# Hybrid decoder layer on eight cores: pairs of squares added on GpSimd, finer waits, paired output blocks, another list of steps

**Profile.** One profiled execution on the slowest core, in us unless ns is written; L12 is line 12 of the kernel. 1 busy time (PEld: TensorE's weight loads), 2 busy tenths in 40 slices (PEclk: granted clock), 3 DMA queues, 4 the chain that ended last, 5 costly groups with the idle time before them and its releaser, 6 DMA issues.

```text
span 2041.3 us, 29415 instructions; the slowest of 8 cores (2020.4 to 2041.3 us)
## 1 busy us (share of the span) xinstructions
PE 1751.7 (86%) x9340; PEld 817.4 (40%) x9340; DVE 1399.4 (69%) x2257; ACT 1036.6 (51%) x1636; POOL 399.9 (20%) x485
## 2 busy tenths in 40 slices
PE   2947585679879999999998999999898999999995
PEld 0723133234434344444543453444443444444442
DVE  6686369664757768866877697867786678565433
ACT  7545365554355554655456546554565455443322
POOL 0202122052122231114012401231121212120100
PEclk7869897789889999999999999999999999999998
DMA  8737886469898656556544754474555654453352
GB/s 190 169 125 153 187 243 197 118 161 263 215 221 233 229 189 204 183 202 214 197 173 170 249 211 170 171 238 181 182 181 194 210 198 165 167 184 140 128 171 77
DMA packets 84663, 380.36 MB, mean 186 GB/s; under 512 B 10272, under 2 KB 22816, under 8 KB 50080
## 3 DMA queue, kind: packets, MB, share of 16 engines
q1 hardware_dynamic: 71328, 336.78, 48.0%
q0 software_dynamic: 13184, 41.70, 11.7%
HBM read 330.99 MB, written 70.25 MB: 197 GB/s over the span
## 4 chain that ended last, share of the span: by engine, by line
PE 54%; DVE 20%; issue 8%; DMA 8%; ACT 7%; POOL 2%; DVEq 1%; SPq 0%; ACTq 0%; POOLq 0%
PE bank L487 25%; PE bank L704 11%; PE bank L681 5%; PE bank L637 3%; PE bank L369 2%; DVE R L980 2%; POOL UG L1701 2%; DMA sc_a<-ST 2%; DVE R L975 1%; DMA R<-sc_z 1%; DVE xc L991 1%; ACT R L1405 1%; DMA UG<-U 1%; DVE R__62_104 L1018 1%; PE bank L536 1%
## 5 line engine op out<-in xcount | busy, mean ns | idle before, releaser
L487 PE MATMUL bank<-h2b,ring 128*128 128x512 bf16 x2048 | 458.4, 381 | 28.3 <-ACT rl L1610 14.3
L704 PE MATMUL bank<-ffb,ring 128*128 128x512 bf16 x2048 | 454.6, 380 | 6.4 <-DVE ffb L1238 3.6
L1714 POOL TENSOR_SCALAR R<-R,vecs 128x512 f32<-128x512 f32 x192 | 239.7, 1259 | 705.5 <-ACT h2b L1405 382.6
L487 PEld LDWEIGHTS bank<-h2b,ring 128*128 128x128 bf16 x2048 | 198.9, 98 | 271.0 <-issue 42.1
L704 PEld LDWEIGHTS bank<-ffb,ring 128*128 128x128 bf16 x2048 | 199.5, 98 | 247.6 <-issue 11.8
L1238 DVE TENSOR_TENSOR ffb<-rl 128x512 bf16<-128x512 f32 x256 | 173.1, 695 | 167.4 <-ACT rl L1610 166.5
L1610 ACT ACTIVATE rl<-bank 128x512 f32<-128x512 f32 x256 | 147.5, 592 | 161.0 <-PE bank L487 134.3
L487 PE MATMUL bank<-hb,ring 128*128 128x512 bf16 x768 | 172.8, 382 | 30.6 <-ACT hb L1405 24.1
L1177 DVE SCALAR_TENSOR_TENSOR R<-R,bank 128x512 f32<-128x512 f32 x128 | 85.3, 684 | 92.4 <-PE bank L681 52.2
L1701 POOL DMA_DIRECT2D UG<-U x128 | 70.8, 562 | 322.8 <-ACT U L1459 319.9
L1555 ACT ACTIVATE bb<-R 128x1024 bf16<-128x1024 f32 x64 | 67.3, 1053 | 130.8 <-DVE R L1177 130.7
(11 more groups left out here) (257 smaller groups left out, 2656.1 us busy)
## 6 DMA issues: line engine op xcount, KB each, us to landing
ring<-bf_ff1a SPq DMA_DIRECT2D x28, 1024.0 KB, 5.3
ring<-bf_ff2a SPq DMA_DIRECT2D x28, 1024.0 KB, 5.6
ring<-bf_ff1b SPq DMA_DIRECT2D x28, 1024.0 KB, 6.5
ring<-bf_ff2b SPq DMA_DIRECT2D x28, 1024.0 KB, 6.0
ring<-sc_c SPq DMA_DIRECT2D x28, 896.0 KB, 5.5
ring<-bf_in SPq DMA_DIRECT2D x21, 1024.0 KB, 6.8
xt<-xT SPq DMA_DIRECT2D x16, 1024.0 KB, 7.6
sc_z<-xt SPq DMA_DIRECT2D x8, 2048.0 KB, 12.6
```

Of the source, the lines that this page charges most:

```text
L487: ins = PE.matmul(b[:], w[:, m % 4, kt, :], rhs(kt), start=kt == 0, stop=kt == 7)
L704: ins = PE.matmul(b[:], w[:, m % 2, kt, :], ffb[:, kt, :], start=kt == 0, stop=kt == 15)
L1714: POOL.tensor_scalar(out=r[:, kt, :], in0=r[:, kt, :], scalar1=vc(gname, kt), scalar2=vc(bname, kt), op0=ALU.mult, op1=ALU.add).then_inc(S ...
```

**Starting point.**

- median of 3 runs: 2044.32 us (2041.71 to 2286.92)
- profiled execution: 2042.35 us
- its span, slowest core (2 of 0 to 7): 2041.3 us
- TensorE busy: 1751.7 us (86%), 9340 matmuls
- VectorE busy: 1399.4 us (69%)
- ScalarE busy: 1036.6 us (51%)
- GpSimd busy: 399.9 us (20%)
- chain that ended last: PE 54%, DVE 20%, issue 8%, DMA 8%, ACT 7%, POOL 2%

**Task.**

```python
h = layer_norm(x, ln_in_g, ln_in_b)
z = h @ w_in                      # 1024 -> 1536: S5 input, RG-LRU input, gate
y = concat(rms_norm(s5(z)), rms_norm(rglru(z)))
h = layer_norm(ALPHA * h + y @ w_mix_out, ln1)
h = layer_norm(ALPHA * h + cross_attention(h, layer_norm(mem)), ln2)
h = layer_norm(ALPHA * h + square(relu(h @ w_ff1)) @ w_ff2, ln3)

def layer_norm(x, g, b):
    mu = mean(x); var = mean(square(x - mu))
    return (x - mu) * rsqrt(var + 1e-5) * g + b
```

**Modification.** The squares of a norm are kept in f32, two tile pairs at a time (one pair in the last norm), in small buffers where eight bf16 tiles stood before. GpSimd adds the two tiles of a pair into one bf16 tile, and TensorE sums four such tiles instead of eight. The norm of the memory (`m_`) keeps its eight squares. The square of a pair waits until the pair that used its buffer before has been added; ScalarE's square of the input covers two tiles instead of four. `dve_norm` centres and scales by two tiles instead of four, and TensorE and ScalarE wait for single pieces: each affine for its two tiles, each sum of a norm for its pair, and the first two output blocks of a linear layer, of the scores, of the attention output and of each second feed-forward matmul are computed side by side (`pe_two`), with a wait before each input tile. `ORDER` is another list over the same steps; it is left out here. Also left out: the new buffers' places, and the same wait counts elsewhere. The first scores are paired in the way of `pe_two`. `yxb`, `ba` and `E` keep the sums of tile pairs, and the upper halves of `ba` and `E` now take the sums of squares of the middle norms.

```diff
...
@@ -213,15 +214,18 @@
     ar.at = at_xm
     P = [ar.new(f"P{i}", [128, 4, 2, MEM], BF16) for i in range(2)]
     ar.at = at_ysq
-    ysq = ar.new("ysq", [128, 8, NT], BF16)
+    y_sq2 = ar.new("y_sq2", [128, 2, NT], F32)
+    y_sp = ar.new("y_sp", [128, 4, NT], BF16)
     ar.at = at_xt
     xc = ar.new("xc", [128, 4, NT], F32)
     l_y32 = ar.new("l_y32", [128, 4, NT], F32)
     ar.at = at_hb
     g_y32 = ar.new("g_y32", [128, 4, NT], F32)
+    ar.at = at_ug
+    n_sq2 = ar.new("n_sq2", [128, 4, NT], F32)
     ar.at = at_hb
     n_xb = ar.new("n_xb", [128, 4, NT], BF16)
-    n_sq = UG
+    n_sp = hb[:, 4:8]
     U = UG[:, 0:4]
     GG = UG[:, 4:8]
     l_sq4 = GG
@@ -359,14 +363,17 @@
 
 
 
-    def stats(f, k, bm, bq, xb, nxb, sq, nsq):
-        PE.wait_ge(S[f + "xb"], nxb)
+    def stats(f, k, bm, bq, xb, nxb, sq, nsq, px, ps, tiles_sq=4):
+
         for i in range(4):
+            if i * px % 4 == 0:
+                PE.wait_ge(S[f + "xb"], nxb - px + 1 + i * px // 4)
             ins = PE.matmul(bm[:], ones_ln[:], xb[:, i, :], start=i == 0, stop=i == 3)
         ins.then_inc(S[f + "pm"], 1)
-        PE.wait_ge(S[f + "sq"], nsq)
-        for i in range(8):
-            ins = PE.matmul(bq[:], ones_ln[:], sq[:, i, :], start=i == 0, stop=i == 7)
+        for i in range(tiles_sq):
+            if i * ps % tiles_sq == 0:
+                PE.wait_ge(S[f + ("sq" if tiles_sq == 8 else "sp")], nsq - ps + 1 + i * ps // tiles_sq)
+            ins = PE.matmul(bq[:], ones_ln[:], sq[:, i, :], start=i == 0, stop=i == tiles_sq - 1)
         ins.then_inc(S[f + "pq"], 1)
 
     def pe_program():
...
@@ -477,9 +484,27 @@
                     yield
         yield
 
-    def pe_linear(banks, key, name, rhs, mm, ev, n0):
+    def pe_two(banks, keys, ev, n0, lhs, rhs, last, sem, n_sem, mm):
+
+        b0 = claim(banks, keys[0], ev, n0 + 1)
+        b1 = claim(banks, keys[1], ev, n0 + 2)
+        for kt in range(last):
+            PE.wait_ge(S[sem], n_sem + kt + 1)
+            i0 = PE.matmul(b0[:], lhs(0, kt), rhs(kt), start=kt == 0, stop=kt == last - 1)
+            i1 = PE.matmul(b1[:], lhs(1, kt), rhs(kt), start=kt == 0, stop=kt == last - 1)
+        i0.then_inc(S[mm], 1)
+        i1.then_inc(S[mm], 1)
+
+    def pe_linear(banks, key, name, rhs, mm, ev, n0, sem=None, n_sem=0):
 
         for m in range(W32[name].shape[0] * 4):
+            if m < 2 and sem is not None:
+                if m == 0:
+                    w = ring_take(name, 0, mm, n0 + 4)[:].rearrange("p (g kt c) -> p g kt c", g=4, kt=8)
+                    pe_two(banks, ((*key, 0), (*key, 1)), ev, n0, lambda i, kt: w[:, i, kt, :], rhs, 8, sem, n_sem, mm)
+                else:
+                    yield
+                continue
             if m % 4 == 0:
                 w = ring_take(name, m // 4, mm, n0 + m + 4)[:].rearrange("p (g kt c) -> p g kt c", g=4, kt=8)
             b = claim(banks, (*key, m), ev, n0 + m + 1)
@@ -559,13 +584,12 @@
             PE.wait_ge(S["consts"], 1)
         bm = claim(BF, ("nm", n), "n_mean", 2 * (n + 1))
         bq = claim(BF, ("nq", n), "n_var", n + 1)
-        stats("n_", n, bm, bq, n_xb, n + 1, n_sq, 2 * (n + 1))
+        stats("n_", n, bm, bq, n_xb, 2 * (n + 1), n_sp, 4 * (n + 1), 2, 4)
         yield
 
         for _ in range(4):
             yield
-        PE.wait_ge(S["n_aff"], 8 * (n + 1))
-        yield from pe_linear(BF, ("in", n), "in", lambda kt: hb[:, kt, :], "in_mm", "in_ev", 12 * n)
+        yield from pe_linear(BF, ("in", n), "in", lambda kt: hb[:, kt, :], "in_mm", "in_ev", 12 * n, "n_aff", 8 * n)
 
         yield
         yield
...
@@ -666,16 +702,20 @@
         yield
         for _ in range(4):
             yield
-        PE.wait_ge(S["x_aff"], 16 * n + 8)
         yield from pe_scores(n)
         yield
         for hd in range(4):
             pe_probs(n, hd)
             yield
-        PE.wait_ge(S["pt"], 8 * (n + 1))
         for m in range(8):
             if m % 4 == 0:
                 w = ring_take("o", 2 * (n // 4) + m // 4, "o_mm", 8 * n + m + 4)[:].rearrange("p (kt c) -> p kt c", kt=8)
+            if m < 2:
+                if m == 0:
+                    pe_two(BX, (("o", n, 0), ("o", n, 1)), "o_ev", 8 * n, lambda i, kt: w[:, kt, 128 * i:128 * i + 128],
+                           lambda kt: E[:, kt, :], 8, "pt", 8 * n, "o_mm")
+                    yield
+                continue
             b = claim(BX, ("o", n, m), "o_ev", 8 * n + m + 1)
             for kt in range(8):
                 ins = PE.matmul(b[:], w[:, kt, 128 * (m % 4):128 * (m % 4) + 128], E[:, kt, :], start=kt == 0, stop=kt == 7)
@@ -689,16 +729,18 @@
 
     def pe_y(n):
         for hf in range(2):
-            if hf == 0:
-                PE.wait_ge(S["x_aff"], 16 * n + 16)
             yield from pe_linear(BY, ("f1", n, hf), "ff1" + "ab"[hf], lambda kt: h2b[:, kt, :], "ff1_mm", "relu",
-                                 32 * n + 16 * hf)
+                                 32 * n + 16 * hf, None if hf else "x_aff", 16 * n + 8)
             for m in range(8):
                 u = 16 * n + 8 * hf + m
                 if m % 2 == 0:
                     w = ring_take("ff2" + "ab"[hf], m // 2, "ff2_mm", u + 2)[:].rearrange("p (g kt c) -> p g kt c", g=2, kt=16)
-                if m == 0:
-                    PE.wait_ge(S["ffb"], 32 * n + 16 * (hf + 1))
+                if m < 2:
+                    if m == 0:
+                        pe_two(BY, (("f2", n, hf, 0), ("f2", n, hf, 1)), "ff2_ev", u, lambda i, kt: w[:, i, kt, :],
+                               lambda kt: ffb[:, kt, :], 16, "ffb", 32 * n + 16 * hf, "ff2_mm")
+                    yield
+                    continue
                 b = claim(BY, ("f2", n, hf, m), "ff2_ev", u + 1)
                 for kt in range(16):
                     ins = PE.matmul(b[:], w[:, m % 2, kt, :], ffb[:, kt, :], start=kt == 0, stop=kt == 15)
...
@@ -970,16 +1012,30 @@
         DVE.wait_ge(S[f + "pq"], k + 1)
         DVE.scalar_tensor_tensor(out=t[:], in0=bq[:], scalar=LN_EPS, in1=t[:], op0=ALU.add,
                                  op1=ALU.subtract).then_inc(S[f + "var"], 1)
-        for h in range(2):
-            rh = r[:, 4 * h:4 * h + 4, :]
-            centred = dve_own.mark(DVE.tensor_tensor(out=rh, in0=rh, in1=mean[:].unsqueeze(1).to_broadcast([128, 4, NT]),
-                                                     op=ALU.subtract))
-            yield
-            DVE.wait_ge(S[f + "rstd"], k + 1)
+        def centre(h):
+            rh = r[:, 2 * h:2 * h + 2, :]
+            return dve_own.mark(DVE.tensor_tensor(out=rh, in0=rh, in1=mean[:].unsqueeze(1).to_broadcast([128, 2, NT]),
+                                                  op=ALU.subtract))
+
+        def scale(h, centred):
+            rh = r[:, 2 * h:2 * h + 2, :]
             DVE.wait_ge(*centred)
-            DVE.tensor_tensor(out=rh, in0=rh, in1=t[:].unsqueeze(1).to_broadcast([128, 4, NT]),
+            DVE.tensor_tensor(out=rh, in0=rh, in1=t[:].unsqueeze(1).to_broadcast([128, 2, NT]),
                               op=ALU.mult).then_inc(S[f + "nrm"], 1)
-            yield
+
+        c0 = centre(0)
+        c1 = centre(1)
+        yield
+        DVE.wait_ge(S[f + "rstd"], k + 1)
+        scale(0, c0)
+        scale(1, c1)
+        yield
+        c2 = centre(2)
+        c3 = centre(3)
+        yield
+        scale(2, c2)
+        scale(3, c3)
+        yield
 
     def dve_conv(n, t):
         q = 4 * n + t
@@ -1082,15 +1138,15 @@
         DVE.wait_ge(S["d_xt0"], 16 * (n + 1))
         if n:
             DVE.wait_ge(S["g_out"], 4 * n)
-        DVE.tensor_tensor(out=n_xb[:, 0:2], in0=xt[:, 0:4:2, :], in1=xt[:, 1:4:2, :], op=ALU.add)
+        DVE.tensor_tensor(out=n_xb[:, 0:2], in0=xt[:, 0:4:2, :], in1=xt[:, 1:4:2, :], op=ALU.add).then_inc(S["n_xb"], 1)
         yield
         DVE.wait_ge(S["d_xt1"], 16 * (n + 1))
         DVE.tensor_tensor(out=n_xb[:, 2:4], in0=xt[:, 4:8:2, :], in1=xt[:, 5:8:2, :], op=ALU.add).then_inc(S["n_xb"], 1)
         yield
         yield
 
-        DVE.wait_ge(S["n_sq"], 2 * (n + 1))
-        DVE.wait_ge(S["n_xb"], n + 1)
+        DVE.wait_ge(S["n_sq"], 4 * (n + 1))
+        DVE.wait_ge(S["n_xb"], 2 * (n + 1))
         yield from dve_norm("n_", n, BF["nq", n], xt, n_mean, n_t)
         for _ in range(7):
             yield
@@ -1400,8 +1456,9 @@
         ACT.activation(t[:], t[:], AF.Exp, scale=-0.5).then_inc(S[f + "rstd"], 1)
 
     def act_affine(f, k, h, dst, r, gname, bname):
-        ACT.wait_ge(S[f + "nrm"], 2 * k + h + 1)
         for kt in range(4 * h, 4 * h + 4):
+            if kt % 2 == 0:
+                ACT.wait_ge(S[f + "nrm"], 4 * k + kt // 2 + 1)
             ACT.activation(dst[:, kt, :], r[:, kt, :], AF.Identity, bias=vc(bname, kt),
                            scale=vc(gname, kt)).then_inc(S[f + "aff"], 1)
 
...
@@ -1548,11 +1609,13 @@
         yield
         yield
 
-    def act_square_pairs(n, ev):
+    def act_square_pairs(n, k, ev):
         r = R[n % 2]
         for i in range(4):
```

(108 more changed lines are left out.)

**After the run.** New time over old: 1.004, so close to no change.

The changed kernel takes 2049.88 us (median of 8 executions) against 2044.44 us before; the ratio is 1.004, interval 1.0022 to 1.0058. It is slower by 0.4%. The forecast was 2018 us, with 1988 to 2040 us as the range. The median of the kernel before was 2046.09 and 2045.94 us beside the experiments. The ratios with their intervals leave out executions in which one die ran at a lower clock, and so does the time of the kernel without adds, the mean of its two undisturbed executions of four; the medians are over all executions, and leaving those out moves none of the others by more than 1.5 us.

The account below looks back on a forecast made before the run. The prediction took TensorE to bound the kernel from 620 to 1720 us. Its sum was 2044.3 - 27.6 (matmuls) - 6 (finer waits, paired blocks) + 8 (adds) = 2018.7, written as 2018 us, range 1988 to 2040 us.

Parts of the forecast that it names:

- TensorE bounds the steady stretch: From 620 to 1720 us: TensorE sets the time, busy 205.77 of 220 us from 1060 to 1280 at clock 0.99.
- 27.6 us for 128 matmuls: Sums of squares in 32 norms: four matmuls instead of eight, 0.216 us each, a gain of 27.6 us.
- Each last norm is charged one add, 8 us in all: Eight last norms: one GpSimd add of 1.33 us lengthens each chain, about 11 us, of which 8 were charged.
- the strongest way to the other side: All 32 norms: adds wait behind GpSimd's affines or transfers, ScalarE stalls, relu comes late; 1.5 us each, 48 us, 2066 us.
- In the middle and input norms the list can hide it: Middle and input norms: the list can hide the chain's extra GpSimd add, so nothing was charged there.
- The new list is worth nothing either way: Order of steps in the whole kernel: the new list was counted as 0 us.
- the adds' term: All 32 norms: 27.6 us gained by fewer matmuls, against 8 us charged for the last norms' adds.
- Finer waits and paired blocks give 6 us: Start and end of the kernel only: TensorE can start before the last affine, a gain of some 6 us.

**Why the prediction was wrong.**

**The main cause, outright.** The pairwise adds on GpSimd cost about 102 us and saved 27.6. With eight squares per norm on TensorE again and all else of the change kept, the kernel took 1975.4 us against 2049.9: the net loss of 74.5 us is measured, and the 27.6 us, from 0.216 us a matmul, are an estimate. The new list of steps hid most of that loss: it is worth 84.2 us without the adds (2059.6 to 1975.4 us) and 77.7 with them. Finer waits, paired blocks and VectorE's norm in smaller pieces cost 13.6 us under the old list. The sum is 13.6 - 84.2 + 74.5 = 3.9 us. It must come out so, as each term starts where the last ended; the 5.4 us that were measured differ by the 1.5 us between two medians of the kernel before.

**"TensorE bounds the steady stretch" fits the runs, and 27.6 us for 128 matmuls is the price at full clock.** But TensorE's busy time fell by 9.3 us only. From 620 to 1720 us it now stops eight times for 2.5 us or more, against three times before and once without adds, and its granted clock in that stretch is 0.97 against 0.99 and 1.00. That the lower clock makes up the missing 18 us is argued from these rows and not measured by itself. Around one last norm it stopped for 4.69, 6.43 and 1.43 us; the granted clock was 0.50 (1.2 GHz) in the rows from the sums until after the last of these stops, with 8 matmuls in 3 us, and 1.00 (2.4 GHz) in the row from 1096 us, with 21 in 4 us. With the last norm's adds out the stops at that norm were 2.59, 0.48 and 1.43 us and the clock was 1.00 on both sides of the last one. Nor is this a matter of adds alone: in the kernel before, the clock was 0.50 too after a stop of 5.60 us for a transfer (1462 to 1464 us). The Trainium skill, page "Trainium Architecture — The Big Picture", section "What this means for kernel authors", says that the matmul array runs at 1.2 or 2.4 GHz depending on recent activity; the trace agrees.

**"Each last norm is charged one add, 8 us in all" was the term most mis-sized.** The adds of the last norm cost about 49 us: with them alone taken out the kernel took 2007.5 us, 42.4 less, with 6.9 us of matmuls given back. I had taken the price of one GpSimd operation, 1.33 us, for the length of the wait. GpSimd works its list in order, and in four row blocks an add stood behind the eight affines of the next row block, which took from 8.91 to 13.52 us there. In one of them the last square was ready at 1082.2 us and its add began at 1087.5. TensorE's wait for these adds was 29.5 us in total, 3.7 a norm and 6.43 at most, and the clock stayed at 0.50 through the longest. How the rest of the 49 us divides among the slow matmuls, VectorE and ScalarE's 16.9 us of waits for a free buffer was not taken apart. The prediction named this queue as the strongest way to the other side, at 1.5 us in each of 32 norms and 2066 us; it had that outside its range and gave it no chance of its own.

**"In the middle and input norms the list can hide it" was wrong in kind.** The wait was hidden (2.3 us in all on TensorE), the cost wasn't: about 52.8 us for these 24 norms. I had looked for the adds' cost on the chain from square to sum only, and a large part lay beside it. When GpSimd made 124 adds of a constant tile that no engine waited for, the kernel took 2024.4 us against 1975.4, and VectorE was busy 1492.6 us against 1411.0. (Those adds are of all norms, so this doesn't say how much falls on the 24.) Two centring operations that VectorE does in 2.35 us took 3.42 beside one add. VectorE already had 169 of 220 us, so it came late with the last norm's pairs: TensorE waited 4.35 us for it at a place where it waited 0.67 without adds. Two centrings in a row beside adds make up 2.1 us of that lateness; the rest came from further back. By the Trainium skill, "SBUF — State Buffer", section "Who interferes with whom", a VectorE instruction with two inputs in SBUF contends with a GpSimd instruction that reads SBUF, and one with at most one such input, outside VectorE's two-port modes, doesn't. The trace agrees where adds overlap: of the operations on two SBUF tiles, one group grew from 777 to 1026 ns and another from 685 to 937, while those with one input in PSUM stayed at 684 and 682. It also shows that VectorE isn't always the one held up: two scalings on two SBUF tiles took 2.35 us beside GpSimd's affines. How much of the 49 us is VectorE's longer operations and how much is GpSimd's own later affines and transfers was not taken apart.

**"The new list is worth nothing either way" was wrong by about 80 us**, in the kernel's favour. I had nothing in the rows to price it, and a list that decides the order of every engine can't be set to zero; the honest term was a wide one. That 2049.9 us lies only 32 us from the forecast and 10 over the upper end of the range is luck: the adds' term was 94 us too low (-27.6 + 8 forecast, +74.5 measured), the list's 84 us too high (0 forecast, -84.2 measured), and the term of the finer waits and pairs 20 us too low (-6 forecast, +13.6 measured under the old list). The forecast's own sum is 2018.7, which it wrote as 2018.

**"Finer waits and paired blocks give 6 us" was wrong.** With single blocks in place of pairs the kernel took 2053.4 us, the same as the changed kernel within the intervals. Pairs need two free banks of three while the last norm's two sums hold two, which is a wait of 10.0 us for `y_t`, also in the kernel without adds; without pairs TensorE waits for the input tiles instead, 14.3 and 7.4 us where it was 7.4 and 3.4. Together with the norm in smaller pieces these parts cost 13.6 us under the old list. What they are worth under the new one was not measured.

**What to carry to other kernels.**

Before work moves to an idle engine, ask three things of its price: how long the longest thing ahead of it in that engine's list takes, which other engine it slows while it runs, and what a stop of the bounding engine costs after it ends. An engine that is 20% busy isn't free if its neighbour is at 69% and they slow each other. And when a change of several parts moves the time by almost nothing, undo the parts one by one: here a gain of 84 us and losses of 75 and 14 us lay under 0.4%.

**What was not expected of the hardware.**

- A GpSimd add of two 128x512 f32 tiles took 1.26 us at least and 2.30 at most, and VectorE's `ig<-ig,xc`, on two SBUF tiles, 0.68 us at least and 1.78 at most in the same run. One pair of rows shows both at once: an add that began at 821.67 us took 1.77 us, and an `ig<-ig,xc` that began at 822.23 took 1.76. Each can be longer by half a microsecond to a full one beside the other. The Trainium skill, "SBUF — State Buffer", section "Who interferes with whom", says that the shared port pair is an exclusive lock; the rows fit it, and don't show which of the two held it when.
- Two VectorE scalings took 2.35 us beside GpSimd's affines and 2.35 us at another place of the same trace (1068.83 us) where GpSimd was idle. Without adds the same step took 2.76 us beside affines. Eight affines took from 8.91 to 13.52 us in four row blocks of the changed kernel. So overlap costs now one engine and now the other, and a mean over all executions hides it: the median of `ig<-ig,xc` stayed at 685 ns when its mean rose to 937.
- Stops of 2.59, 0.48 and 1.43 us around one norm left the granted clock at 1.00, while after one of 4.69 us it was at 0.50, and it stayed there through a further stop of 6.43 us and the 8 matmuls of the 3 us from 1092 on. So the cost of a stop is its length and the slow matmuls behind it.
